# Staging and casting the background weights on GpSimd, with the second norm's gain moved to the activations

## The chip, the cores and the metric

The kernel runs on all 8 cores of one Trainium2 chip. Each core works on one of the 8 prompt sequences (2048 tokens) and on 16 of the 128 decoding sequences (128 tokens), with all weights read by every core. The metric is the device time in microseconds of the slowest core. The profile is of that core, core 0.

## The reference

One layer of a hybrid decoder trunk, then a last norm. A short convolution and an S5 state-space group run side by side, and a SwiGLU follows:

```python
xn = rms_norm(x, norm_mix)
b_g, c_g, xc, u = split(xn @ w_in)                    # 4 x 512 columns
conv_out = b_g * causal_depthwise_conv3(c_g * xc)
ssm_out  = GLU(Re(C h_t) + D * u_t),  h_t = Lbar h_{t-1} + Bbar u_t
x  = x + concat(conv_out, ssm_out) @ w_out
hn = rms_norm(x, norm_ffn)
x  = x + (silu(hn @ w_gate) * (hn @ w_up)) @ w_down   # d_ff = 2816
y  = rms_norm(x, norm_final)
```

`rms_norm(x, g)` is x divided by its root mean square, times the gain g per column. The outputs are y for prompt and sample tokens and the new convolution and state caches.

## The kernel before

The Python program emits instructions engine by engine in the order in which it runs: `E(eng, fn, reads, writes)` appends one instruction to that engine's list, and works out from the buffers read and written which semaphores it waits for. Every engine then runs its own list strictly in that order. "pe" is TensorE, "act" ScalarE, "dve" VectorE, "pool" GpSimd, and "sp" SyncE, which issues most DMAs. DMAs that GpSimd issues stand in the POOL list, between its computing instructions.

The program has three parts. First come loads of small parameters and `prep_part1` (L436), which builds the state-space tables: short VectorE operations on 128x16 tiles, then on GpSimd six memsets of 128x512 (L469 to L474), then eight VectorE copies into the cleared tiles (L478 to L481), and then seven steps of a complex product on VectorE (`cmul`, L431 to L434), with TensorE transposes (L493) and ScalarE copies (L498) beside them. The second part is block "s", the 128 sample tokens: `load_h0` (TensorE L614), a norm with transposes (`norm_transpose`, L717), the 16 tiles of the input projection (TensorE L780), the rest of the tables (`prep_part3`), convolution and state space, the output projection (L1001) and the SwiGLU (L1021, L1037). The third part is four blocks "p" of 512 prompt tokens each.

All large weights arrive as float32 and are used as bfloat16. In block "s" each weight tile goes through `stage_cast` (L320): SP loads it into one of three staging buffers STG (L328), ScalarE or VectorE casts it (L334, L336) or casts it and multiplies it by the norm's gain per input row (L340 is eight ScalarE instructions of 128x128, L343 one VectorE instruction of 128x1024). The cast tile is then stored by GpSimd's queue to a scratch tensor in DRAM (L368), from where every block reads it back (L371). The tiles of w_in are cast this way where they are used, always on ScalarE. All others are background jobs: 16 tiles of w_out (128x512, 256 KB in float32), 22 tile pairs of w_gate and w_up (128x1024 each, 512 KB each) and 44 tiles of w_down (128x512). They wait in the list `bg`, and `E` pops one job after every third ScalarE or VectorE instruction that it emits. So their loads, casts and stores stand interleaved with part one and with block "s", from `prep_part1` on. `bg_flush` ahead of the output projection emits what is left.

```python
if bg and not bg_state["busy"] and eng in ("act", "dve"):
    bg_state["n"] += 1
    if bg_state["n"] % BG_EVERY == 0:          # BG_EVERY = 3
        bg_state["busy"] = True
        bg.pop(0)()
```

`norm_transpose` is called twice in every block. For each 128 tokens VectorE scales the rows into XN (L719), TensorE transposes XN in eight 128x128 pieces into two PSUM banks (L726), and ScalarE copies each bank of 128x512 out (L729). The second call, with DST = HT, feeds the SwiGLU, whose weights before already hold the gain G2C.

Of the kernel before, what the change touches and what calls it, by code (L numbers as in the profile page):

```python
# [140 lines left out]
def build_nc():  # L141
# [24 lines left out]
    wg_d = dt_in("wg", [D, DFF]).ap()  # L166
    wu_d = dt_in("wu", [D, DFF]).ap()
# [16 lines left out]
    with ExitStack() as st, nc.allow_non_contiguous_dma(reason="small param layouts"):  # L184
        P = Prog(nc, st)
# [489 lines left out]
        def wo_reqs():  # L675
            return [(("wo", k, half), (lambda t, k=k, half=half: [(
                t[:, :], wout_d[k * 128:(k + 1) * 128, half * 512:(half + 1) * 512], None)]),
                wout_s[k, :, half * 512:(half + 1) * 512]) for half in range(2) for k in range(8)]

        def gu_reqs():  # L680
            return [(f, (lambda t, f=f: [
                (t[:, 0, :, :], wg_d[:, f * 128:(f + 1) * 128].rearrange("(k p) c -> p k c", p=128), G2C[:, :]),
                (t[:, 1, :, :], wu_d[:, f * 128:(f + 1) * 128].rearrange("(k p) c -> p k c", p=128), G2C[:, :])]),
                wgu_s[f, :, :, :, :]) for f in range(NF)]

        def wd_reqs():
            return [(("wd", f, half), (lambda t, f=f, half=half: [(
                t[:, :], wd_d[f * 128:(f + 1) * 128, half * 512:(half + 1) * 512], None)]),
                wd_s[f, :, half * 512:(half + 1) * 512]) for half in range(2) for f in range(NF)]

        for rq in wo_reqs():
            bg.append(lambda rq=rq: r_w.get(True, *rq))
        for rq in gu_reqs():
            bg.append(lambda rq=rq: r_gu.get(True, *rq))
        for rq in wd_reqs():
            bg.append(lambda rq=rq: r_w.get(True, *rq))

        handover([b_cst], [b_tmp])
        prep_part1()
# [16 lines left out]
        def norm_transpose(nt, DST, b_dst, colbase):  # L716
            rmsnorm_stats_all(nt, colbase)  # L717
            for t in range(nt):
                E("dve", lambda e, t=t: e.tensor_scalar(  # L719
                    out=XN[:], in0=XB[:, t, :], scalar1=SS[:, colbase + t:colbase + t + 1], scalar2=None,  # L720
                    op0=ALU.mult), reads=[b_xb[t], b_ss], writes=[b_xn])
                for hh in range(2):
                    bk, bb = next_bank()
                    for kk in range(4):
                        k = hh * 4 + kk
                        E("pe", lambda e, bk=bk, kk=kk, k=k: e.matmul(  # L726
                            bk[:, kk * 128:(kk + 1) * 128], lhsT=XN[:, k * 128:(k + 1) * 128], rhs=identb[:, :],
                            start=True, stop=True), reads=[b_xn, b_identb], writes=[bb], signal=(kk == 3))
# [9 lines left out]
        def do_block(kind, bi):  # L738
# [378 lines left out]
```

How the kernel before makes its waits and increments, by code:

```python
                def body(e):  # L120
                    for waits, fn, inc in self.ops[engname]:
                        for k, v in waits:
                            if k in self.final_chans:
                                v = self.final_chans[k].count
                            e.wait_ge(self.sem[k], v)
                        ins = fn(e)
                        if inc is not None:
                            ins.then_inc(self.sem[inc[0]], inc[1])
                    for en, ch in self.finals:
                        if en == engname and ch.count > 0:
                            e.wait_ge(self.sem[ch.key], ch.count)
```

## Time and profile before

| | us |
|---|---|
| median of the 2 runs | 1737.89 |
| lowest and highest run | 1726.39 and 1749.40 |
| the profiled execution, its own time | 1719.97 |
| its span, core 0 (first to last instruction) | 1718.4 |
| spans of the 8 cores | 1710.3 to 1718.4 |

Outside the span lie 1.6 us. In the rows below, times are microseconds from the span's start, and the last number of a group's row is the mean in nanoseconds. A row of the timeline gives start, duration, engine, line, operation, output and input, a count, and in brackets how long the engine had been idle and which instruction ended that.

### The profile page before, as it was taken

The numbers are of one execution on the slowest core, as the hardware profiler recorded it, in microseconds if no ns is written. First come the engines' busy times: TensorE is split into PE (matmuls) and PEld (weight loads), VectorE is DVE, ScalarE is ACT, GpSimd is POOL, SyncE is SP. The second block draws the span as 40 slices with busy tenths as digits, with TensorE's granted clock in tenths as the row PEclk, the third lists the DMA queues.
The fourth block names the chain that finished last, engine by engine and source line by source line (L and its number), as shares of the span: only waits on it lengthen the run. The fifth ranks groups of instructions, "written<-read, shape, count | busy, mean of one in ns | idle before, by whom it ended". The sixth has DMA issues, their size and how long they took to land.

```text
span 1718.4 us, 22886 instructions; the slowest of 8 cores (1710.3 to 1718.4 us)
## 1 busy us (share of the span) xinstructions
PE 1017.4 (59%) x7740; PEld 573.8 (33%) x7740; DVE 511.2 (30%) x1068; ACT 397.1 (23%) x855; POOL 75.6 (4%) x141
## 2 busy tenths in 40 slices
PE   0112242042656527699746969927769965576993
PEld 0112131012442305444332734414634423263441
DVE  0244411216410277211117321124621112722211
ACT  0134424252220310321120231021132112023101
POOL 0120012211000000000000000000000000000000
PEclk9998555555677658899966979967879986788997
DMA  3478955770166311234342124431124433202442
GB/s 33 113 227 265 272 178 183 235 221 15 49 207 188 105 31 44 68 123 140 106 142 57 58 85 151 141 134 58 43 68 143 139 112 115 74 11 95 150 142 89
DMA packets 169266, 206.70 MB, mean 120 GB/s; under 512 B 28478, under 2 KB 128350, under 8 KB 169088
## 3 DMA queue, kind: packets, MB, share of 16 engines
q1 hardware_dynamic: 159184, 172.38, 34.1%
q0 software_dynamic: 9968, 32.86, 4.9%
q8 instruction: 64, 1.05, 0.2%
q14 instruction: 50, 0.41, 0.1%
HBM read 172.34 MB, written 32.85 MB: 119 GB/s over the span
## 4 chain that ended last, share of the span: by engine, by line
PE 48%; DMA 18%; DVE 15%; ACT 9%; issue 5%; SPq 4%; DVEq 1%; POOL 0%; ACTq 0%; POOLq 0%
PE bank L1021 19%; PE bank L1037 9%; PE bank L780 4%; DMA STG<-wg 4%; PE bank L1001 3%; PE bank L939 3%; PE bank L950 3%; ACT XN L708 3%; DMA STG<-w_in 2%; DVE L2T L842 2%; DMA STG<-wd 2%; DMA STG<-wu 2%; DMA RGU<-wgu_s 2%; PE bank L726 2%; DMA XB<-xp 2%
## 5 line engine op out<-in xcount | busy, mean ns | idle before, releaser
L1021 PE MATMUL bank<-SETUPT,RGU 128*128 128x512 bf16 (+1 forms) x1760 | 344.9, 363 | 23.6 <-DMA RGU<-wgu_s 17.6
L780 PE MATMUL bank<-ARENA,RWIN 128*128 128x512 bf16 (+1 forms) x640 | 176.8, 418 | 166.8 <-DVE L2T L842 94.0
L1021 PEld LDWEIGHTS bank<-SETUPT,RGU 128*128 128x128 bf16 x1760 | 168.3, 104 | 199.3 <-issue 39.4
L1037 PE MATMUL bank<-RW,ARENA 128*128 128x512 bf16 x748 | 171.4, 387 | 7.7 <-DMA RW<-wd_s 7.7
L780 PEld LDWEIGHTS bank<-ARENA,RWIN 128*128 128x128 bf16 x640 | 69.5, 112 | 272.1 <-issue 233.0
L1027 DVE TENSOR_TENSOR ARENA<-bank,SETUPT 128x512 bf16<-128x512 f32 (+1 forms) x110 | 67.3, 612 | 310.9 <-PE bank L1021 282.5
L726 PE MATMUL bank<-identb,XN 128*128 128x128 bf16 x272 | 34.4, 306 | 184.9 <-DVE XN L719 177.0
L708 ACT ACTIVATE XN<-XB 128x1024 bf16<-128x1024 f32 x51 | 53.9, 1056 | 312.7 <-DVE SS L706 294.6
L1025 ACT ACTIVATE SETUPT<-bank 128x512 f32<-128x512 f32 (+1 forms) x110 | 58.6, 533 | 278.5 <-PE bank L1021 277.5
L1037 PEld LDWEIGHTS bank<-RW,ARENA 128*128 128x128 bf16 x748 | 73.3, 98 | 104.9 <-issue 21.6
L493 PE MATMUL bank<-identf,SETUPT 128*128 128x128 f32 x128 | 29.8, 427 | 121.1 <-DVE SETUPT L434 59.6
L726 PEld LDWEIGHTS bank<-identb,XN 128*128 128x128 bf16 x272 | 26.3, 138 | 194.7 <-issue 194.7
L340 ACT ACTIVATE RGU<-STG,G2C 128x128 bf16<-128x128 f32 x176 | 53.8, 388 | 70.8 <-DMA STG<-wg 70.8
L1043 DVE TENSOR_TENSOR XB<-bank,XB 128x512 f32<-128x512 f32 x34 | 21.3, 684 | 162.0 <-PE bank L1037 162.0
L493 PEld LDWEIGHTS bank<-identf,SETUPT 128*128 128x128 f32 x128 | 27.8, 329 | 123.0 <-issue 123.0
L1001 PE MATMUL bank<-RW,ARENA 128*128 128x512 bf16 x272 | 62.8, 389 | 4.7 <-DVE ARENA L989 1.8
L867 ACT CAST ZB<-L2T 128x256 bf16<-128x256 f32 x32 | 13.1, 409 | 214.3 <-DVE L2T L865 188.8
L939 PE MATMUL bank<-UB,KT 128*128 128x64 bf16 (+1 forms) x560 | 58.4, 275 | 0.0
L939 PEld LDWEIGHTS bank<-UB,KT 128*128 128x128 bf16 x560 | 55.4, 115 | 2.5 <-issue 0.3
L1057 POOL DMA_DIRECT2D yp<-SETUPT x16 | 8.6, 536 | 986.5 <-DVE SETUPT L1050 978.8
L343 DVE TENSOR_TENSOR RGU<-STG,G2C 128x1024 bf16<-128x1024 f32 x22 | 27.0, 1226 | 71.3 <-DMA STG<-wu 71.2
L340 ACT ACTIVATE RWIN<-STG,G1C 128x128 bf16<-128x128 f32 x128 | 40.2, 389 | 29.0 <-DMA STG<-w_in 28.0
(197 smaller groups left out, 974.2 us busy)
## 6 DMA issues: line engine op xcount, KB each, us to landing
RGU<-wgu_s SPq DMA_DIRECT2D x110, 512.0 KB, 3.4
RW<-wd_s SPq DMA_DIRECT2D x220, 128.0 KB, 2.2
RWIN<-win_s SPq DMA_DIRECT2D x64, 256.0 KB, 2.7
STG<-wg SPq DMA_DIRECT2D x22, 512.0 KB, 7.6
STG<-wu SPq DMA_DIRECT2D x22, 512.0 KB, 6.7
wgu_s<-RGU POOLq DMA_DIRECT2D x22, 512.0 KB, 7.4
STG<-wd SPq DMA_DIRECT2D x44, 256.0 KB, 4.3
RW<-wout_s SPq DMA_DIRECT2D x80, 128.0 KB, 2.7
```

The source lines that it names most:

```text
L340: E("act", lambda e, k=k: e.mul(out=dst_ap[:, k, :], in_=view[:, k, :], mul=gain[:, k:k + 1]), reads=rd, writes=([kbufs[k]] if kbufs is no ...
L493: E("pe", lambda e, b_=b_, src=src, j=j: e.matmul(b_[:, j * 128:(j + 1) * 128], lhsT=src[:, 4 * j:4 * j + 4, :].rearrange("p k c -> p (k c)"),
L708: E("act", lambda e, t=t: e.activation(out=XN[:], in_=XB[:, t, :], func=AF.Square, accum_out=SS[:, colbase + t:colbase + t + 1]), reads=[b ...
L726: E("pe", lambda e, bk=bk, kk=kk, k=k: e.matmul(bk[:, kk * 128:(kk + 1) * 128], lhsT=XN[:, k * 128:(k + 1) * 128], rhs=identb[:, :], start ...
L780: E("pe", lambda e, bk=bk, wt=wt, k=k: e.matmul(bk[:, 0:NT], lhsT=wt[:, k, :], rhs=XT[:, k, 0:NT], start=(k == 0), stop=(k == 7)), reads=[ ...
L939: E("pe", lambda e, bk=bk, j=j, tau=tau, s=s: e.matmul(bk[:, s:NT:8], lhsT=KT[:, j, tau, :], rhs=UB[:, j, s - tau:NT:8], start=False, stop ...
L950: E("pe", lambda e, bk=bk, k=k, pr=pr, s=s, ri=ri, last=last: e.matmul(bk[32 * k:32 * k + 32, s:NT:8], lhsT=CH[:, pr, s, ri, :], rhs=zsrc( ...
L1001: E("pe", lambda e, bk=bk, wt=wt, k=k, t=t: e.matmul(bk[:, :], lhsT=MIX[:, k, t * 128:(t + 1) * 128], rhs=wt[:, :], start=(k == 0), stop=( ...
L1021: E("pe", lambda e, bk=bk, wt=wt, gi=gi, k=k: e.matmul(bk[:, 0:NT], lhsT=wt[:, gi, k, :], rhs=HT[:, k, 0:NT], start=(k == 0), stop=(k == 7 ...
L1025: E("act", lambda e, bg=bg, si=si: e.activation(out=SIL[si][:, 0:NT], in_=bg[:, 0:NT], func=AF.Silu), reads=[bbg], writes=[b_sil[si]])
L1027: E("dve", lambda e, bu=bu, si=si, f=f: e.tensor_tensor(out=ACT_[:, f * 512:f * 512 + NT], in0=bu[:, 0:NT], in1=SIL[si][:, 0:NT], op=ALU.m ...
L1037: E("pe", lambda e, bk=bk, wt=wt, f=f, t=t: e.matmul(bk[:, :], lhsT=ACT_[:, f * 512 + t * 128:f * 512 + (t + 1) * 128], rhs=wt[:, :], star ...
```

## The change

The background jobs leave the list `bg` and are emitted in one piece, right ahead of `prep_part1`, all on GpSimd. Each job has one part (w_out, w_down) or two (w_gate and w_up): 16 + 44 + 44 = 104 parts. Per part GpSimd issues the load into one of two staging buffers (laid into columns of ARENA that block "s" does not use, in rows of 128 elements, that is 512 bytes), casts it itself (`tensor_copy`), and after a job's last part issues the store to scratch. The load of the next part is issued ahead of the cast of this one. `bg_flush` is gone. The gain of the second norm is no longer multiplied into w_gate and w_up; the second `norm_transpose` multiplies it in when it empties PSUM, with eight ScalarE instructions of 128x128 per 128 tokens in place of two copies of 128x512. The tiles of w_in are staged as before.

```diff
         def gu_reqs():
             return [(f, (lambda t, f=f: [
-                (t[:, 0, :, :], wg_d[...], G2C[:, :]),
-                (t[:, 1, :, :], wu_d[...], G2C[:, :])]),
+                (t[:, 0, :, :], wg_d[...], None),
+                (t[:, 1, :, :], wu_d[...], None)]),
...
-        for rq in wo_reqs():
-            bg.append(lambda rq=rq: r_w.get(True, *rq))
-        for rq in gu_reqs():
-            bg.append(lambda rq=rq: r_gu.get(True, *rq))
-        for rq in wd_reqs():
-            bg.append(lambda rq=rq: r_w.get(True, *rq))
+        AR3 = ARENA[:, 0:4096].rearrange("p (r c) -> p r c", c=256)
+        bgst = [AR3[:, 0:8, 64:192], AR3[:, 8:16, 64:192]]
...
+        def bg_load(q):
+            ji, pi = bg_parts[q]
+            src_ap = bg_src(ji, pi)
+            i = q % 2
...
+                view = bgst[i][:, 0:src_ap.shape[1] // 128, :]
+                src_ap = src_ap.rearrange("p (a c) -> p a c", c=128)
+            E("pool", lambda e: e.dma_start(out=view, in_=src_ap), writes=[b_bgst[i]], chan=bgst_ch[i])
+            return view
+        views = {}
+        views[0] = bg_load(0)
+        for q in range(len(bg_parts)):
+            if q + 1 < len(bg_parts):
+                views[q + 1] = bg_load(q + 1)
...
+            E("pool", lambda e, dst_ap=dst_ap, view=view: e.tensor_copy(out=dst_ap, in_=view),
+              reads=[b_bgst[q % 2]], writes=stream.b[si])
+            last_part = (pi == (1 if stream is r_gu else 0))
+            if last_part:
...
+                E("pool", lambda e, sap=sap, t=t: e.dma_start(out=sap, in_=t[:]), reads=stream.b[si], writes=[sbuf],
+                  chan=stream.sch[si])
 
         handover([b_cst], [b_tmp])
         prep_part1()
...
+                    else:
+                        for kk in range(4):
+                            k = hh * 4 + kk
+                            E("act", lambda e, bk=bk, kk=kk, k=k, t=t: e.mul(
+                                out=DST[:, k, t * 128:(t + 1) * 128], in_=bk[:, kk * 128:(kk + 1) * 128],
+                                mul=gain[:, k:k + 1]), reads=[bb, b_G], writes=[b_dst])
...
                 if bi == 0:
+                    handover(b_bgst, mixer_bufs + b_actf)
...
-            if first:
-                bg_flush()
...
-            norm_transpose(nt, HT, b_ht, 4)
+            norm_transpose(nt, HT, b_ht, 4, gain=G2C)
```

The list of GpSimd around the six memsets of `prep_part1`, before. The stores of w_out stand ahead of them and one behind; SETUPT is the tile that holds the tables:

```order
L368 DMA wout_s<-RW 128x512 [waits sem_act]
L368 DMA wout_s<-RW 128x512 [waits sem_dve]
L368 DMA wout_s<-RW 128x512 [waits sem_act]
L469 MEMSET SETUPT 128x512
L470 MEMSET SETUPT 128x512 [waits sem_pool]
L471 MEMSET SETUPT 128x512
L472 MEMSET SETUPT 128x512 [waits sem_pool]
L474 MEMSET SETUPT 128x512
L474 MEMSET SETUPT 128x512 [waits sem_pool]
L368 DMA wout_s<-RW 128x512 [waits sem_dve]
```

The same place in the changed kernel: the last parts of w_down come first, loads at L725, casts at L745, stores at L751 (ARENA is the staging buffer, ch36 and ch37 are the semaphores of its two loads):

```order
L725 DMA ARENA<-wd 128x4x128
L745 CAST RW<-ARENA 128x512 [waits sem_ch36,sem_ch34]
L751 DMA wd_s<-RW 128x512 [waits sem_pool]
L745 CAST RW<-ARENA 128x512 [waits sem_ch37,sem_ch35]
L751 DMA wd_s<-RW 128x512 [waits sem_pool]
L469 MEMSET SETUPT 128x512
L470 MEMSET SETUPT 128x512 [waits sem_pool]
L471 MEMSET SETUPT 128x512
L472 MEMSET SETUPT 128x512 [waits sem_pool]
L474 MEMSET SETUPT 128x512
L474 MEMSET SETUPT 128x512 [waits sem_pool]
L368 DMA win_s<-RWIN 128x1024 [waits sem_act] x16
```

The memsets moved behind all 104 parts, and the stores of w_in behind both.

The list of VectorE from the first copy that needs the memsets, before:

```order
L478 COPY SETUPT<-SETUPT 64x16x16 [waits sem_dve,sem_pool]
L479 COPY SETUPT<-SETUPT 64x16x16 [waits sem_pool]
L480 COPY SETUPT<-SETUPT 64x16x16 [waits sem_dve]
L336 CAST RW<-STG 128x512 [waits sem_ch9,sem_ch33]
L481 TENSOR_SCALAR SETUPT<-SETUPT 64x16x16
...
L431 TENSOR_TENSOR SETUPT<-SETUPT,L1R 128x512 [waits sem_dve]
L343 TENSOR_TENSOR RGU<-STG,G2C 128x1024 [waits sem_ch10]
L431 TENSOR_TENSOR SETUPT<-SETUPT,L1I 128x512 [waits sem_dve] x2
L431 TENSOR_TENSOR SETUPT<-SETUPT,L1R 128x512 [waits sem_dve]
L343 TENSOR_TENSOR RGU<-STG,G2C 128x1024 [waits sem_ch9]
L433 TENSOR_TENSOR SETUPT<-SETUPT 128x512 [waits sem_dve,sem_pool]
```

and after:

```order
L478 COPY SETUPT<-SETUPT 64x16x16 [waits sem_dve,sem_pool]
L479 COPY SETUPT<-SETUPT 64x16x16 [waits sem_pool]
L480 COPY SETUPT<-SETUPT 64x16x16 [waits sem_dve]
L481 TENSOR_SCALAR SETUPT<-SETUPT 64x16x16
...
L431 TENSOR_TENSOR SETUPT<-SETUPT,L1R 128x512 [waits sem_dve]
L431 TENSOR_TENSOR SETUPT<-SETUPT,L1I 128x512 [waits sem_dve] x2
L431 TENSOR_TENSOR SETUPT<-SETUPT,L1R 128x512 [waits sem_dve]
L433 TENSOR_TENSOR SETUPT<-SETUPT 128x512 [waits sem_dve,sem_pool]
```

The casts that waited for a load (ch8 to ch10) left VectorE's list; the wait for GpSimd at the first copy stayed.

ScalarE at the second norm of a prompt block, before and after, for the first two banks:

```order
L729 CAST SETUPT<-bank 128x4x128 [waits sem_pe]
L729 CAST SETUPT<-bank 128x4x128 [waits sem_pe,sem_act] x7
```

```order
L792 ACTIVATE SETUPT<-bank,G2C 128x128 [waits sem_pe]
L792 ACTIVATE SETUPT<-bank,G2C 128x128 [waits sem_act] x3
L792 ACTIVATE SETUPT<-bank,G2C 128x128 [waits sem_pe,sem_act]
L792 ACTIVATE SETUPT<-bank,G2C 128x128 [waits sem_act] x3
```

Eight copies became 32 multiplications, each waiting for the one before it on the same engine.

## Rows read from the trace of the kernel before

**Rows 1.** Busy time by stretch: TensorE, its weight loads, VectorE, ScalarE, GpSimd; clock, DMA share, GB/s.

```profile
core 0: us, PE busy (x) PEld busy (x) DVE busy (x) ACT busy (x) POOL busy (x), PEclk, DMA share, GB/s
97.00:240.00 143.00, 29.77 (x128) 27.76 (x128) 60.96 (x92) 63.24 (x194) 17.75 (x34) 0.74 0.86 256
265.00:388.00 123.00, 33.66 (x384) 15.78 (x384) 17.47 (x61) 52.79 (x156) 27.63 (x51) 0.50 0.71 219
```

**Rows 2.** The chain that ended last, whole run: start, duration, what; samples of the first 390 us.

```profile
116.50 8.89 DMA STG<-wg
...
332.82 4.03 DMA STG<-wd
364.44 6.17 DMA STG<-w_in
```

**Rows 3.** GpSimd's timeline, 0 to 480 us.

```profile
1.05 0.20 POOL L254 MEMSET ones<- 128x128 f32 x1 [0.36 <-POOLq L142]
...
1.83 0.29 POOL L258 CAST identb<-identf 128x128 bf16<-128x128 f32 x1
...
97.18 0.54 POOL L469 MEMSET SETUPT<- 128x512 f32 x1
97.84 0.52 POOL L470 MEMSET SETUPT<- 128x512 f32 x1
```

**Rows 4.** GpSimd's groups by line and shape, whole run.

```profile
L368 POOL DMA_DIRECT2D wd_s<-RW x44 | 24.3, 552 | 102.4 <-ACT RWIN L340 28.7 <-DVE RW L336 18.9 <-DVE SS L706 16.1
...
L978 POOL DMA_DIRECT2D res<-XB x1 | 0.5, 494 | 58.4 <-DVE XB L975 58.4
```

**Rows 5.** DMA issues, whole run: tile, queue, count, KB each, median us from issue to landing.

```profile
STG<-wg SPq DMA_DIRECT2D x22, 512.0 KB, 7.6
STG<-wd SPq DMA_DIRECT2D x44, 256.0 KB, 4.3
...
STG<-w_in SPq DMA_DIRECT2D x16, 512.0 KB, 5.6
...
STG<-wglu SPq DMA_DIRECT2D x4, 256.0 KB, 3.7
XB<-xs SPq DMA_DIRECT2D x1, 512.0 KB, 4.3
```

**Rows 6.** DMA queues from 103 to 232 us: packets, MB, share of 16 engines.

```profile
q1 hardware_dynamic: 43851, 22.34, 65.6%
q0 software_dynamic: 3072, 11.14, 21.5%
```

**Rows 7.** VectorE's timeline, 96 to 262 us.

```profile
98.47 0.51 DVE L478 COPY SETUPT<-SETUPT 64x256 f32<-64x256 f32 x1 [3.54 <-POOL SETUPT L470]
...
129.95 0.69 DVE L433 TENSOR_TENSOR SETUPT<-SETUPT 128x512 f32<-128x512 f32 x1 [0.17 <-DVE SETUPT L431]
136.39 1.23 DVE L343 TENSOR_TENSOR RGU<-STG,G2C 128x1024 bf16<-128x1024 f32 x1 [5.75 <-DMA STG<-wu]
```

**Rows 8.** TensorE's timeline, 228 to 400 us.

```profile
240.29 6.98 PE L614 MATMUL bank<-identf,XB 16*128 16x16 f32 x32 [22.14 <-DMA XB<-h0r]
```

**Rows 9.** ScalarE's timeline, 228 to 412 us.

```profile
367.08 2.44 ACT L340 ACTIVATE RWIN<-STG,G1C 128x128 bf16<-128x128 f32 x8 [2.57 <-DMA STG<-w_in]
...
385.26 2.44 ACT L340 ACTIVATE RWIN<-STG,G1C 128x128 bf16<-128x128 f32 x8
...
407.01 1.28 ACT L586 CAST KT<-bank 32x128 bf16<-32x128 f32 x4
```

**Rows 10.** ScalarE's groups by line and shape, whole run.

```profile
L340 ACT ACTIVATE RWIN<-STG,G1C 128x128 bf16<-128x128 f32 x128 | 40.2, 389 | 29.0 <-DMA STG<-w_in 28.0 <-DMA win_s<-RWIN 1.0
...
L586 ACT CAST KT<-bank 32x128 bf16<-32x128 f32 x28 | 7.2, 256 | 2.3 <-ACT KT L586 0.4
```

**Rows 11.** All engines' timeline at the second norm of one prompt block, 985 to 1018 us.

```profile
1001.20 1.26 ACT L729 CAST SETUPT<-bank 128x512 bf16<-128x512 f32 x2 [1.96 <-PE bank L726]
...
1008.72 9.52 PE L1021 MATMUL bank<-SETUPT,RGU 128*128 128x512 bf16 x31 [1.12 <-ACT SETUPT L729]
```

More of the change, by code:

```diff
@@ L681, in gu_reqs @@
             return [(f, (lambda t, f=f: [
-                (t[:, 0, :, :], wg_d[:, f * 128:(f + 1) * 128].rearrange("(k p) c -> p k c", p=128), G2C[:, :]),
-                (t[:, 1, :, :], wu_d[:, f * 128:(f + 1) * 128].rearrange("(k p) c -> p k c", p=128), G2C[:, :])]),
+                (t[:, 0, :, :], wg_d[:, f * 128:(f + 1) * 128].rearrange("(k p) c -> p k c", p=128), None),
+                (t[:, 1, :, :], wu_d[:, f * 128:(f + 1) * 128].rearrange("(k p) c -> p k c", p=128), None)]),
                 wgu_s[f, :, :, :, :]) for f in range(NF)]
@@ L689, in wd_reqs @@
                 wd_s[f, :, half * 512:(half + 1) * 512]) for half in range(2) for f in range(NF)]
-        for rq in wo_reqs():
-            bg.append(lambda rq=rq: r_w.get(True, *rq))
-        for rq in gu_reqs():
-            bg.append(lambda rq=rq: r_gu.get(True, *rq))
-        for rq in wd_reqs():
-            bg.append(lambda rq=rq: r_w.get(True, *rq))
+        AR3 = ARENA[:, 0:4096].rearrange("p (r c) -> p r c", c=256)
+        bgst = [AR3[:, 0:8, 64:192], AR3[:, 8:16, 64:192]]
+        b_bgst = [Buf("bgst0"), Buf("bgst1")]
@@ new lines, in build_nc @@
+        bgst_ch = [P.chan(), P.chan()]
+        bg_jobs = []
+        for key, pf, sap in wo_reqs():
+            bg_jobs.append((r_w, key, sap, pf))
+        for key, pf, sap in gu_reqs():
+            bg_jobs.append((r_gu, key, sap, pf))
+        for key, pf, sap in wd_reqs():
+            bg_jobs.append((r_w, key, sap, pf))
+        bg_parts = []
+        for ji, (stream, key, sap, pf) in enumerate(bg_jobs):
+            class _T:
+                pass
+            nparts = 2 if stream is r_gu else 1
+            for pi in range(nparts):
+                bg_parts.append((ji, pi))
@@ new lines, in build_nc, with bg_src @@
+        bg_slot = {}
+        def bg_src(ji, pi):
+            stream, key, sap, pf = bg_jobs[ji]
+            t = stream.t[0]
+            return pf(t)[pi][1]
+        def bg_load(q):
+            ji, pi = bg_parts[q]
+            src_ap = bg_src(ji, pi)
+            i = q % 2
+            if len(src_ap.shape) == 3:
+                view = bgst[i]
+            else:
[3 more added lines that the diff above has]
+            return view
@@ new lines, in build_nc @@
+        views = {}
[3 more added lines that the diff above has]
+                views[q + 1] = bg_load(q + 1)
+            ji, pi = bg_parts[q]
+            stream, key, sap, pf = bg_jobs[ji]
+            if pi == 0:
+                si = stream.i % stream.n
+                stream.i += 1
+                bg_slot[ji] = si
+            si = bg_slot[ji]
+            t = stream.t[si]
+            dst_ap = pf(t)[pi][0]
+            view = views.pop(q)
+            if len(dst_ap.shape) == 2:
+                dst_ap = dst_ap.rearrange("p (a c) -> p a c", c=128)
+            E("pool", lambda e, dst_ap=dst_ap, view=view: e.tensor_copy(out=dst_ap, in_=view),
+              reads=[b_bgst[q % 2]], writes=stream.b[si])
+            last_part = (pi == (1 if stream is r_gu else 0))
+            if last_part:
+                sbuf = Buf("scr_%s_%s" % (stream.name, key))
+                scr_bufs[(stream.name, key)] = sbuf
+                E("pool", lambda e, sap=sap, t=t: e.dma_start(out=sap, in_=t[:]), reads=stream.b[si], writes=[sbuf],
+                  chan=stream.sch[si])
@@ L714, in rmsnorm_stats_all, with norm_transpose @@
             E("dve", lambda e: e.reciprocal(out=cols, in_=cols), reads=[b_ss], writes=[b_ss])
-        def norm_transpose(nt, DST, b_dst, colbase):
+        def norm_transpose(nt, DST, b_dst, colbase, gain=None):
             rmsnorm_stats_all(nt, colbase)
@@ L728, in norm_transpose @@
                             start=True, stop=True), reads=[b_xn, b_identb], writes=[bb], signal=(kk == 3))
-                    E("act", lambda e, bk=bk, hh=hh, t=t: e.copy(
-                        out=DST[:, hh * 4:hh * 4 + 4, t * 128:(t + 1) * 128],
-                        in_=bk[:, :].rearrange("p (k c) -> p k c", k=4)), reads=[bb], writes=[b_dst])
+                    if gain is None:
+                        E("act", lambda e, bk=bk, hh=hh, t=t: e.copy(
+                            out=DST[:, hh * 4:hh * 4 + 4, t * 128:(t + 1) * 128],
+                            in_=bk[:, :].rearrange("p (k c) -> p k c", k=4)), reads=[bb], writes=[b_dst])
+                    else:
+                        for kk in range(4):
[3 more added lines that the diff above has]
+                                mul=gain[:, k:k + 1]), reads=[bb, b_G], writes=[b_dst])
         blocks = [("s", 0)] + [("p", i) for i in range(4)]
```

## The prediction

> **What bounds the kernel now.** I read the busy time by stretch first. From 97 to 240 us VectorE works 61 of 143 us, ScalarE 63, TensorE 30, while the DMA engines are 0.86 busy; from 265 to 388 us it is 17, 53 and 34 of 123 us at a DMA share of 0.71 [rows 1]. No computing engine bounds these 266 us. The chain of waits says what does: it runs from load to load of the staging buffers, first of w_gate and w_up, then of w_down and w_in [rows 2]. VectorE's timeline shows how. A 0.69 us step of the tables stands behind a cast of 1.23 us, and that cast had waited 5.75 us for its load [rows 7]. The tables need none of this; they only stand in the same list. What to see is that the setup and block "s" are stretched by background weights, and that the six memsets at 97.18 us [rows 3] release the copies at 98.47 us [rows 7], from which all later work of VectorE hangs.
>
> **The change, part by part.** The casts and their waits leave VectorE and ScalarE. But all 104 parts now stand in GpSimd's list ahead of the memsets, and the copy at L478 still waits for GpSimd. Behind that copy stand, on VectorE, the rest of the tables and all of block "s"; TensorE's transposes, ScalarE's copies and the casts of w_in wait for those in turn. So the tables and block "s" begin after the last background part. Three terms follow: how late the memsets are, how much shorter the way behind them is, and the second norm.
>
> *Term 1, the memsets.* GpSimd begins at about 2.1 us, after the cast of the identity [rows 3]. With two staging buffers, load q+2 can be issued only after cast q and the store behind it, and cast q+2 waits for it to land. So two parts take cast + store + landing.
>
> The cast: 128x128 took 0.29 us on GpSimd [rows 3]. A memset grew from 0.20 us at 128 columns to 0.54 us at 512 [rows 3], that is 0.88 ns a column; with this slope a cast takes 0.63 us at 512 columns and 1.08 us at 1024. If all 0.29 us scaled with the columns, it would be 1.16 and 2.3 us. I take 0.75 and 1.35 us, nearer to the lower end, since the memset is the only row of GpSimd that shows a slope.
>
> The store: 0.55 us to issue [rows 4] and about 0.1 us of waiting for the own cast, as between the memsets [rows 3]: 0.65 us, on every second part for w_gate and w_up.
>
> The landing: 256 KB of w_down took 4.3 us on SP's queue with three in flight; 512 KB took 5.6 us (w_in) to 7.6 us (w_gate) [rows 5]. All loads now run in pieces of 512 bytes, those of w_out and w_down with 512 pieces, those of w_gate and w_up with 1024, and GpSimd writes them. Its issue of 16 rows took 0.49 us and of 128 rows 0.55 us [rows 4]; that slope, 0.06 us for 112 pieces, gives 0.74 and 1.0 us for 512 and 1024 pieces. I take landings of 4.5 us, a little above w_down, and 6.7 us, in the middle between w_in and w_gate, both from the start of the issue.
>
> Two 512-column parts: 0.75 + 0.65 + 4.5 + 0.1 = 6.0 us, 3.0 each, times 60 = 180 us. Two 1024-column parts: 1.35 + 0.33 + 6.7 + 0.1 = 8.5 us, 4.25 each, times 44 = 187 us. With 2.1 us of start and 4.5 us for the first landing the memsets begin at 374 us in place of 97, 277 us later.
>
> Bounds. Below: the DMA engines cannot move this faster than their busy time. 43851 pieces, nearly all of 512 bytes, took 65.6% of 16 engines over 129 us, 31 ns each, and the stores 444 engine-us for 11.1 MB [rows 6]; 38.8 MB of loads and 19.4 MB of stores then need 147 + 48 = 195 us. GpSimd's own work asks for more: 60 x (0.6 + 0.75 + 0.65) + 44 x (0.8 + 1.35 + 0.33) = 229 us, with loads issued near the price of a store. Above: if the issue scaled with the pieces from 0.55 us at 128, it would take 2.2 and 4.4 us, and GpSimd itself would be the limit: 60 x (2.2 + 0.75 + 0.65) + 44 x (4.4 + 1.35 + 0.33) = 484 us.
>
> *Term 2, the way behind the memsets.* From memset to TensorE's L614 it is 97.18 to 240.29 us, 143 us [rows 3, 8]. Without casts in between: 5 us of copies, seven steps of six operations of 0.69 us with a gap of about 0.1 us each, 0.17 us where one needs its forerunner [rows 7] (4.85 us a step, 34 us in all), and 2 us until the last transpose: 41 us. That saves 102 us. From L614 to the first tile of w_in nothing changes. The 16 tiles of w_in take the stretch from 265 to 388 us [rows 1]. After the last background load, ScalarE did seven tiles from 367.08 to 385.26 us, 2.6 us each [rows 9]; 16 of them and 2 us for a late TensorE are 43 us in place of 123. That saves 80 us. From 388 us on no background load is left in either kernel. Together 182 us. The same 182 us could be smaller by 20 if the loads of w_in, three in flight, land late.
>
> *Term 3, the second norm.* In a prompt block ScalarE starts emptying PSUM at 1001.20 us and the SwiGLU's first matmul runs at 1008.72 us, 7.5 us [rows 11]; in this time VectorE and TensorE set the pace, and ScalarE's 1.26 us per 128 tokens were hidden. Now ScalarE has 32 instructions of 128x128. One such with a gain column takes 0.389 us [rows 10]. Each waits for the one before it, and four that did so took 1.28 us [rows 9] at 0.256 us each [rows 10], which leaves 0.085 us between two. So 32 x 0.474 = 15.2 us, 7.7 more, times 4 blocks is 31 us; block "s" with 8 instructions pays 2.5 us. Nothing hides it, because the first matmul reads all of HT. If they overlapped as the casts of w_in do (2.44 us for eight [rows 9]), it would be 9.8 us, 2.3 more, 11 us in all. I take 34 us: the list has the wait.
>
> Sum: 277 - 182 + 34 = +129 us, on the profiled execution's 1719.97 us 1849 us. The median of the two runs stands 18 us higher; on it the time is 1867 us, and that is my forecast, slower. A measurement of this kernel tells about 2% from no change.
>
> **The rivals.**
>
> *GpSimd is never held up by its loads* (the other side: not slower). If a load lands before its buffer is wanted, GpSimd's own work of 229 us is all that counts; the memsets come at 236 us, and the sum is 139 - 182 + 34 = -9 us, 1729 us on the median, no change. The point from which it decides is a landing of 2.5 us for 256 KB and 3.2 us for 512 KB. Against it: even four loads of w_glu on nearly idle queues took 3.7 us, and one of 512 KB 4.3 us [rows 5]. With a norm at its lower price it would be faster by 32 us, hardly 2%. The Trainium skill, "DMA: Bandwidth & Descriptors", section "Anatomy of one DMA — SWDGE (gpsimd) path", fits a DMA from GpSimd by 2.0 us plus its bytes over 436 GB/s; by that estimate the landings are 2.6 and 3.2 us, and the sum would be this rival's. The two rows named here are longer than the fit, so this trace does not bear it out for loads with all eight cores at work.
>
> *Writing the pieces is the limit.* At 2.2 and 4.4 us an issue the memsets come at 491 us: 394 - 182 + 34 = +246 us, 1984 us. For it: no row shows GpSimd issuing more than 128 pieces. Against it: the slope from 16 to 128 rows is slight [rows 4]. The Trainium skill says the same in that section: generation is small, and many descriptors can be emitted before the added cost shows. No run here has shown it at 1024 pieces; by that rule the issue stays near 0.55 us and the forecast falls by some 16 us.
>
> *The change does what it says*, and the casts run beside the setup. Then only terms 2 and 3 count, and at best it is -182 + 34 = -148 us, 1590 us on the median, less any wait of the last projection for its weights. For it: the staging buffers do lie beside block "s" in ARENA. Against it: the order of GpSimd's list, and the semaphore at L478.
>
> **How the numbers follow.** The forecast's mechanism gets 0.72, GpSimd's own work as the limit 0.10, the pieces 0.16, the change as it says 0.02. Landings between 3.5 and 5.5 us (256 KB) and 5.2 and 8 us (512 KB) move the likeliest case between 1805 and 1925 us. The range for 8 in 10 reaches on the low side towards the rival without a wait, 1765 us, and on the high side to the rival with slow pieces, 1985 us. Faster by over 2%: 0.04 (the last rival, and a part of the first). Within 2%: 0.10 (the rest of the first, and the quickest end of the forecast). Slower: 0.86.
>
> **What would show it.** Right: VectorE idle for over 250 us ahead of L478, released by GpSimd's memset, which begins near 374 us; casts on GpSimd that wait for the loads of w_gate and w_down; some 43 us for 16 tiles of w_in; 15 us from the first activation of the second norm to the SwiGLU's first matmul. Wrong: a memset before 300 us, or GpSimd's issues at L725 of over 2 us, or a way from memset to L614 that is longer than 50 us.

## The result and the profile after

The changed kernel takes 1851.5 us, median of 11 runs, against 1735.2 us for the kernel before on the same chip; the ratio is 1.071 with a 95% interval of 1.066 to 1.077. Medians are over all runs; the ratios leave out the runs in which the cores of one or both dies show a lower granted clock, and of the profiles below only that of e9_two_marks, at 1709.0 us, is from such a run. Below, a difference of two ratios is turned into time with 1738 us, the first median of the kernel before. The profiled execution of the changed kernel took 1860.1 us, its slowest core, core 3, a span of 1858.5 us, 140.1 us more than the 1718.4 us of core 0 before. The clock is not what differs: from the first norm of the first prompt block to the end TensorE's mean granted clock is 0.84 before and 0.83 after, and that stretch is 25 us longer, about what the norm takes.

| | before | after | difference | predicted |
|---|---|---|---|---|
| first memset of `prep_part1` | 97.2 us | 385.0 us | +287.8 | +277 |
| memset to end of the w_in casts | 290.5 us | 114.8 us | -175.7 | -182 |
| second norm, five blocks | | | about +30 | +34 |
| everything else | | | about -2 | 0 |

First GpSimd's timeline of the changed kernel (start, duration, what, idle time before it and its releaser): a stall among the w_out parts, and the last parts before the memsets. The last row answers to [rows 3].

```profile
25.47 0.75 POOL L725 DMA_DIRECT2D ARENA<-wout  x1
45.84 0.61 POOL L745 CAST RW<-ARENA 128x512 bf16<-128x512 f32 x1 [19.61 <-DMA ARENA<-wout]
...
381.85 0.56 POOL L751 DMA_DIRECT2D wd_s<-RW  x1 [0.57 <-POOL RW L745]
383.25 0.61 POOL L745 CAST RW<-ARENA 128x512 bf16<-128x512 f32 x1 [0.84 <-DMA ARENA<-wd]
384.43 0.56 POOL L751 DMA_DIRECT2D wd_s<-RW  x1 [0.57 <-POOL RW L745]
384.98 0.54 POOL L469 MEMSET SETUPT<- 128x512 f32 x1
```

The memsets stand directly behind the last store of a part. What they hold up is one row of the page's costliest groups (busy time, mean ns of one, then the idle time in front and its releaser):

```profile
L478 DVE COPY SETUPT<-SETUPT 64x256 f32<-64x256 f32 x2 | 0.8, 398 | 265.9 <-POOL SETUPT L470 265.8
```

VectorE stood still for 265.8 us where the same copy had waited 3.54 us [rows 7]. TensorE, ScalarE and the way behind the memsets, on the same timeline:

```profile
425.97 4.39 PE L614 MATMUL bank<-identf,XB 16*128 16x16 f32 x32
...
448.49 7.11 ACT L340 ACTIVATE RWIN<-STG,G1C 128x128 bf16<-128x128 f32 x24
...
497.38 2.44 ACT L340 ACTIVATE RWIN<-STG,G1C 128x128 bf16<-128x128 f32 x8 [3.23 <-DMA STG<-w_in]
```

From the memset to L614 it is 41.0 us (143 before, [rows 3, 8]); the 16 w_in tiles are cast from 448.5 to 499.8 us. GpSimd's own groups, by line and shape, say what a part costs:

```profile
L745 POOL CAST RGU<-ARENA 128x1024 bf16<-128x1024 f32 x44 | 45.9, 1043 | 48.6 <-DMA ARENA<-wu 46.8 <-DMA ARENA<-wg 1.7
L745 POOL CAST RW<-ARENA 128x512 bf16<-128x512 f32 x60 | 37.0, 616 | 58.5 <-DMA ARENA<-wout 51.7 <-DMA ARENA<-wd 5.4 <-issue 0.3
L725 POOL DMA_DIRECT2D ARENA<-wd x44 | 32.9, 748 | 1.8 <-issue 0.9 <-POOL RGU L745 0.8
L751 POOL DMA_DIRECT2D wd_s<-RW x44 | 24.5, 558 | 26.0 <-POOL RW L745 25.0 <-issue 1.0
L725 POOL DMA_DIRECT2D ARENA<-wu x22 | 19.7, 894 | 1.5 <-issue 1.5
```

Last the loads (tile, queue, count, KB each, median us from issue to landing):

```profile
ARENA<-wg POOLq DMA_DIRECT2D x22, 512.0 KB, 5.5
...
ARENA<-wd POOLq DMA_DIRECT2D x44, 256.0 KB, 3.2
STG<-w_in SPq DMA_DIRECT2D x16, 512.0 KB, 6.7
```

Read together, the 104 parts have three limits, not one. The 16 w_out parts end at 95 us, with two stalls of 19.6 and 16.1 us in them. The 44 w_gate and w_up parts take 3.9 us each, and 46.8 us of waiting for w_up shows that two staging buffers pace them. The 44 w_down parts take 2.65 us each and wait only 5.4 us for loads: 0.62 of cast, 0.57 of waiting for that cast, 0.56 of store and 0.75 of the next load's issue are 2.5 us of GpSimd's own.

### The profile page after: what moved, and what is told of

The parts are those of the page before. It is cut to its first block, busy times and chain, and to the rows that moved or that the text cites. A ratio compares the mean times of both kernels' runs of the same rounds, so it can differ in the third digit from the quotient of the medians.

```text
span 1858.5 us, 22740 instructions; the slowest of 8 cores (1836.1 to 1858.5 us)
## 1 busy us (share of the span) xinstructions
PE 1005.8 (54%) x7740; PEld 565.7 (30%) x7740; DVE 481.6 (26%) x1019; ACT 354.6 (19%) x748; POOL 243.2 (13%) x349
## 4 chain that ended last, share of the span: by engine, by line
PE 43%; DMA 20%; DVE 14%; ACT 8%; issue 7%; POOL 6%; DVEq 1%; SPq 0%; ACTq 0%; POOLq 0%
PE bank L1083 18%; PE bank L1099 8%; DMA ARENA<-wu 6%; DMA ARENA<-wout 4%; PE bank L844 4%; PE bank L1063 3%; PE bank L1003 3%; ACT SETUPT L792 3%; PE bank L1014 3%; ACT XN L764 2%; DVE SETUPT L431 2%; DMA ARENA<-wd 2%; DVE L2T L906 2%; DMA RGU<-wgu_s 1%; DMA XB<-xp 1%
## 5 line engine op out<-in xcount | busy, mean ns | idle before, releaser
L844 PE MATMUL bank<-ARENA,RWIN 128*128 128x512 bf16 (+1 forms) x640 | 172.7, 413 | 115.2 <-DVE L2T L906 94.4
L493 PE MATMUL bank<-identf,SETUPT 128*128 128x128 f32 x128 | 23.1, 355 | 308.1 <-DVE SETUPT L480 295.0
L493 PEld LDWEIGHTS bank<-identf,SETUPT 128*128 128x128 f32 x128 | 21.5, 262 | 309.6 <-issue 309.6
L478 DVE COPY SETUPT<-SETUPT 64x256 f32<-64x256 f32 x2 | 0.8, 398 | 265.9 <-POOL SETUPT L470 265.8
L498 ACT CAST BLT<-bank 128x512 bf16<-128x512 f32 x16 | 9.4, 586 | 307.7 <-PE bank L493 307.7
L792 ACT ACTIVATE SETUPT<-bank,G2C 128x128 bf16<-128x128 f32 x136 | 50.0, 367 | 22.3 <-PE bank L782 9.9
```

Of the source, the lines that this page charges most:

```text
L493: E("pe", lambda e, b_=b_, src=src, j=j: e.matmul(b_[:, j * 128:(j + 1) * 128], lhsT=src[:, 4 * j:4 * j + 4, :].rearrange("p k c -> p (k c)"),
L792: E("act", lambda e, bk=bk, kk=kk, k=k, t=t: e.mul(out=DST[:, k, t * 128:(t + 1) * 128], in_=bk[:, kk * 128:(kk + 1) * 128], mul=gain[:, k ...
L844: E("pe", lambda e, bk=bk, wt=wt, k=k: e.matmul(bk[:, 0:NT], lhsT=wt[:, k, :], rhs=XT[:, k, 0:NT], start=(k == 0), stop=(k == 7)), reads=[ ...
```

## The experiments

Theory: the order of GpSimd's list holds up the setup, and the second norm pays for its gain. Rival theories are named with each run.

| run | ratio to before | 95% interval |
|---|---|---|
| changed kernel | 1.071 | 1.066 to 1.077 |
| e1_memsets_first | 1.042 | 1.036 to 1.047 |
| e2_no_gain | 1.055 | 1.049 to 1.062 |
| e3_three_buffers | 1.034 | 1.028 to 1.041 |
| e4_repair | 0.989 | 0.985 to 0.994 |
| e5_own_ring | 0.958 | 0.953 to 0.964 |
| e6_ring_split | 0.956 | 0.952 to 0.961 |
| e7_gain_only | 1.016 | 1.011 to 1.022 |
| e8_after_params | 1.094 | 1.084 to 1.103 |
| e9_two_marks | 0.946 | 0.940 to 0.951 |
| e10_two_marks_third | 0.943 | 0.933 to 0.954 |

**The six memsets ahead of the parts.**

```diff
+        prep_memsets()          # BDR, NBDI, CHN[0], CHN[1]
         views = {}
         views[0] = bg_load(0)
```

> The six memsets of the setup stand ahead of the 104 parts in GpSimd's list; the stores of w_in still stand behind them. Theory (the order of GpSimd's list holds the setup): VectorE no longer waits some 266 us at L478, the tables are done and TensorE's L614 comes near 165 us instead of 426, three tiles of w_in are cast, and the fourth waits until GpSimd reaches the first store of w_in at about 385 us. The last tile of w_in ends near 430 us instead of 500, and the time falls by 60 to 75 us, to some 1780. Rival (the background work is too slow on GpSimd wherever the memsets stand, so block s waits for its weights all the same): the time falls by less than 15 us.

The ratio falls by 0.030, 52 us, below what was expected, though the two intervals leave some 13 us either way. The setup did what the theory says: the last w_in tile ends at 429 us, 430 expected. VectorE's waits (engine, line, releaser, us in total, times, longest) show what holds it until then:

```profile
DVE ZN L962 <- PE bank L869: 229.9, 1, 229.9
```

The wait at L478 is gone, and a wait of 229.9 us stands further down the same program. The stores of the cast w_in tiles are GpSimd's too, behind the parts, and the fourth tile needs the first one's buffer. The order of the list is shown to be the cause; one move only carries the wait to the next consumer. What fell short lies behind w_in: from the second norm of block "s" to the first norm of the first prompt block it is 106.7 us in this profile and 99.4 us in that of the changed kernel, and why is not shown.

**The norm without its gain.**

```diff
-            norm_transpose(nt, HT, b_ht, 4, gain=G2C)
+            norm_transpose(nt, HT, b_ht, 4)
```

> The second norm empties PSUM with two copies of 128x512 again; the gain of norm_ffn is left out altogether. Theory: 32 self-waiting activations cost 7 us per prompt block and 2 us in block s, so the time falls by 28 to 32 us. Rival (ScalarE's 32 instructions are hidden behind TensorE and VectorE, and the longer block comes from the clock of TensorE or from loads): less than 10 us.

0.016 less, 28 us, as the theory has it. The intervals leave some 15 us either way; the traces are sharper. The two timelines at the second norm of the second prompt block, first of the changed kernel, then of this one:

```profile
1122.71 14.62 ACT L792 ACTIVATE SETUPT<-bank,G2C 128x128 bf16<-128x128 f32 x32 [1.97 <-PE bank L782]
...
1137.48 3.15 PE L1083 MATMUL bank<-SETUPT,RGU 128*128 128x512 bf16 x7 [8.38 <-ACT SETUPT L792]
```

```profile
1113.68 1.26 ACT L786 CAST SETUPT<-bank 128x512 bf16<-128x512 f32 x2 [1.96 <-PE bank L782]
...
1121.20 9.01 PE L1083 MATMUL bank<-SETUPT,RGU 128*128 128x512 bf16 x28 [1.12 <-ACT SETUPT L786]
```

From ScalarE's first instruction to the SwiGLU's first matmul it is 14.8 us with the gain and 7.5 us without, the figure of [rows 11].

**The gain moved, nothing else.** The kernel before, with its interleaved casts, and only the gain taken from the casts to the norm:

```diff
-                (t[:, 0, :, :], wg_d[...], G2C[:, :]),
+                (t[:, 0, :, :], wg_d[...], None),
...
-            norm_transpose(nt, HT, b_ht, 4)
+            norm_transpose(nt, HT, b_ht, 4, gain=G2C)
```

> The kernel before, with only the gain moved: the casts of w_gate and w_up without it (one ScalarE copy of 1024 columns in place of eight multiplies, a VectorE copy in place of a multiply), still in the interleaved background of ScalarE and VectorE, and the second norm with eight multiplies a tile as in the changed kernel. Theory (the background is paced by its loads, ScalarE waiting 70.8 us for STG<-wg against 53.8 us of multiplies, so that cheaper casts give back 0 to 15 us; the norm costs 28 to 32): 13 to 32 us slower than before, ratio 1.007 to 1.018. Rival (the 22 tiles with eight multiplies each lie on the path of the prep phase; a copy of 1024 columns in place of them saves some 45 us of ScalarE): not slower, ratio 0.985 to 1.0.

1.016, 28 us slower, from the other side the same price. ScalarE's group for the w_gate tiles in this run:

```profile
L334 ACT CAST RGU<-STG 128x1024 bf16<-128x1024 f32 x22 | 23.0, 1044 | 104.3 <-DMA STG<-wg 104.3
```

The copies cost 23.0 us where the multiplies had cost 53.8, and the wait for the loads grew from 70.8 to 104.3 us: what the casts lost in work they spent waiting. The rival is out.

**A third staging buffer.**

```diff
-        bgst = [AR3[:, 0:8, 64:192], AR3[:, 8:16, 64:192]]
+        bgst = [..., ..., XB[:, 3, :].rearrange("p (r c) -> p r c", c=128)]
...
-            if q + 1 < len(bg_parts):
+            if q + 2 < len(bg_parts):
```

> A third staging buffer (a token tile of XB that block s does not use), two loads ahead of the cast. Theory (two buffers make the parts of w_gate and w_up wait for their landing): a part of w_gate or w_up takes 3.0 to 3.2 us instead of 3.9, one of w_down 2.5 instead of 2.65; the memsets begin 35 to 45 us earlier, near 345 us, and the time falls by as much. Rival (the DMA engines or the memory, shared by eight cores, set the pace): landings grow with three in flight, and the time falls by less than 10 us.

0.037 less, 64 us, more than expected. The memsets begin at 306.85 us, 78 us earlier. Loads of w_up now land after 6.5 to 6.8 us in place of 5.4, so landings grow, as the rival has it, but the casts hardly wait for them. The third buffer lies in XB and has groups of its own:

```profile
L746 POOL CAST RGU<-ARENA 128x1024 bf16<-128x1024 f32 x29 | 30.3, 1045 | 7.3 <-DMA ARENA<-wg 3.8 <-DMA ARENA<-wu 3.4
L746 POOL CAST RGU<-XB 128x1024 bf16<-128x1024 f32 x15 | 15.7, 1045 | 5.6 <-DMA XB<-wu 5.2 <-DMA XB<-wg 0.4
L746 POOL CAST RW<-ARENA 128x512 bf16<-128x512 f32 x41 | 25.5, 621 | 20.3 <-DMA ARENA<-wout 20.3
```

The waits of the w_gate and w_up casts fall from 48.6 to 12.9 us. So with two buffers the landing is on the path, not the DMA engines' throughput. The surplus over the expectation is w_out, whose stalls on core 3, the slowest in both profiles, fall from 51.7 to 21.5 us, 1.2 us of it for loads into XB. How much of this the second load ahead gives back is less sure: in the changed kernel these stalls are 50 to 52 us on four cores and 33 to 37 us on the other four, in this run 21 to 24 us on all eight.

**The parts wait for the small parameter loads.** This asks for the cause of the stalls in w_out.

```diff
             E("pool", lambda e: e.dma_start(out=view, in_=src_ap),
+              reads=[b_par, b_cst, b_osc] if q == 0 else [],
               writes=[b_bgst[i]], chan=bgst_ch[i])
```

> The changed kernel, with the first load of a part made to wait until the small parameter loads on SP (the B, C and step tables and the cache) have landed. Theory (the two waits of 16 to 20 us for w_out loads, in which no queue shows traffic, come from w_out loads and element-wise parameter loads holding each other up): GpSimd starts its parts some 12 us later, the 16 w_out parts then take about 3 us each, no wait for a w_out load is above 8 us, the memsets begin 25 to 40 us earlier than 385 us, and the time falls by 20 to 40 us against the changed kernel. Rival (the stall has nothing to do with the parameter loads; eight cores reading the same weights, or the first loads of a run, are slow in any case): the waits stay and the memsets begin 5 to 15 us later, time unchanged or up to 15 us more.

A miss: 0.022 more, 39 us slower, where 20 to 40 us faster were expected. The memsets begin at 421 us, 36 us later. GpSimd's first load, a cast behind it, and SP's queue in the meantime:

```profile
73.66 1.72 POOL L725 DMA_DIRECT2D ARENA<-wout  x2 [71.53 <-DMA OSC<-cc]
78.12 0.61 POOL L746 CAST RW<-ARENA 128x512 bf16<-128x512 f32 x1 [2.74 <-DMA ARENA<-wout]
```

```profile
23.42 11.46 SPq L283 DMA_DIRECT2D LDT<-ldt  x1
34.92 0.66 SPq L286 DMA_DIRECT2D BR<-br  x1
35.63 9.37 SPq L289 DMA_DIRECT2D BI<-bi  x1
45.04 18.37 SPq L308 DMA_DIRECT2D SETUPT<-cr  x16
```

Two things are shown. Once the parameter loads have landed, no w_out load is waited for longer than 2.74 us on this core and 4.8 us on any, so the stalls belong to that stretch; whether the parameter loads make them or something else of the first 70 us is not separated. And SP needs over 70 us for these loads on this core and its neighbour with no load of a weight beside them, 11.46 us for one issue of 4 KB, so w_out is not needed for that. The step that failed is the start: I had taken the landing of the first tables, 12 us, for that of all parameters. The other six cores of this run reach the loads of w_glu, the next in SP's list, at 53 to 55 us, as all eight do in the kernel before (52 to 54). In the changed kernel it is 61 to 63 us on four cores, so the parts beside them cost some 8 us, and 78 to 81 us on the other four, the same four whose w_out stalls add up to 50 to 52 us. Why some cores take this much longer, with single issues of 7 to 16 us, stays open.

**Everything small off GpSimd's list, or ahead of the parts.**

```diff
+        prep_memsets()          # the six, and KT
...
-                    E("pool", lambda e: e.dma_start(out=scratch_ap, in_=t[:]), ...
+                    E("act", lambda e: e.dma_start(out=scratch_ap, in_=t[:]), ...
...
-            V(lambda e: e.memset(K0F, 0.0), "pool")
+            V(lambda e: e.memset(K0F, 0.0))
```

The memsets of CHN in `prep_part3` go to VectorE as well, and the stores of convs, res and ims to SP.

> As the first, and all other work of block s leaves GpSimd's list: the stores of w_in go to ScalarE's queue, the memsets of the second table part to VectorE (one, of KT, goes ahead of the parts), two state stores to SP. Theory: nothing in block s waits for GpSimd but the weights themselves. w_in ends near 240 us, the output projection waits for the RW buffers, which the parts of w_down use until about 390 us, and block s ends near 510 us instead of 698: the time falls by 170 to 200 us, to some 1660. Rival (GpSimd's casts hold VectorE back, or the loads of both kinds crowd each other): the tables and w_in stretch and the parts end later than 420 us, and the time falls by less than 130 us.

0.082 less, 143 us, and 1.1% faster than the kernel before: less than the theory's 170, more than the rival's 130. TensorE reaches the h0 transposes at 163 us. TensorE's longest wait is the one that was foreseen, but it ends later:

```profile
PE bank L1068 <- DMA RW<-wout_s: 98.5, 10, 84.7
```

The output projection of block "s" reads w_out through the ring RW, whose buffers the w_down parts were still using until 435 us, where 390 were expected. The rival named this sign, parts that end later than 420 us, and its cause is there in part: the loads of both kinds crowd each other. The waits of the casts for w_up grow from 46.8 to 78.6 us, w_in lands after 10.6 us in place of 6.7, and its last tile ends at 263 us in place of the expected 240:

```profile
L749 POOL CAST RGU<-ARENA 128x1024 bf16<-128x1024 f32 x44 | 46.9, 1067 | 84.4 <-DMA ARENA<-wu 78.6 <-DMA ARENA<-wg 5.8
```

```profile
STG<-w_in SPq DMA_DIRECT2D x16, 512.0 KB, 10.6
```

**A ring of their own for the w_down parts.**

```diff
+        r_bd.t = [XB[:, 3, i * 256:(i + 1) * 256].bitcast(BF16) for i in range(4)]
...
-            bg_jobs.append((r_w, key, sap, pf))      # w_down
+            bg_jobs.append((r_bd, key, sap, pf))
```

> e4_repair, with the w_down parts cast into four slots of their own (bf16 slots in the fourth block of XB, which holds nothing until the first prompt block), so that the loads of the stored w_out for block s no longer wait for the ring RW that the w_down parts fill. In e4_repair TensorE waited 85 us at the output projection of block s for those loads (98.5 us in all at that line). Theory (the end of the parts on GpSimd, not the size of their work, is what was waited for, and most of the 85 us is work of block s that can run beside the w_down parts): the wait falls below 15 us, block s ends when the last w_down part is stored, and the time falls by 60 to 90 us against e4_repair, to about 1640 us (ratio to the kernel before 0.93 to 0.96). Rival (the parts are needed by the next line anyway, so that the wait only moves to the down projection of block s): less than 25 us, ratio above 0.975.

0.031 less, 54 us with some 12 us either way, a little under the expected 60. The same wait, in this kernel:

```profile
PE bank L1078 <- DMA RW<-wout_s: 14.7, 7, 8.5
```

**The gain on two engines**, in two steps:

```diff
+                    elif hh == 1:
+                        E("dve", lambda e, ...: e.tensor_tensor(out=DST[:, 4:8, ...], in0=bk[...],
+                            in1=gain[:, 4:8].unsqueeze(2).to_broadcast([128, 4, 128]), op=ALU.mult),
+                          reads=[bb, b_G], writes=[b_dst])       # e9: writes=[b_ht2]
```

> e5_own_ring, with the gain of the second norm shared by two engines: four ScalarE multiplies on the first bank of a tile as now, and one VectorE multiply of 128x512 with the gain broadcast on the second bank. Theory (the norm is paced by ScalarE's eight multiplies a tile at 0.37 us and more; VectorE has room between its 0.75 us scalings): 4 to 7 us a prompt block less, 16 to 28 us in all, ratio 0.01 to 0.016 below e5_own_ring. Rival (VectorE's scaling of the next tile now waits behind its multiply, so that the pace is VectorE's): under 8 us.

0.002 less, not to be told from nothing. The theory that two engines would share the work failed here, and only half for the rival's reason. The lines below are ScalarE's for two tiles of 128 tokens in this kernel:

```profile
640.50 1.75 ACT L811 ACTIVATE SETUPT<-bank,G2C 128x128 bf16<-128x128 f32 x4 [1.97 <-PE bank L795]
644.59 1.75 ACT L811 ACTIVATE SETUPT<-bank,G2C 128x128 bf16<-128x128 f32 x4 [2.33 <-PE bank L795]
```

Four multiplies take 1.75 us, yet a tile takes 4.09: VectorE's multiply waits for ScalarE's, since both write HT, which the kernel tracks as one buffer. The scaling of the next tile does stand behind that multiply, as the rival says, but it is late because the multiply is. Two buffers for the two halves tell the two apart (the SwiGLU's matmuls then wait for both):

> e6_ring_split, with the two halves of the normed tile HT tracked as two buffers. In e6_ring_split a tile took 4.09 us, because VectorE's multiply of the second bank waited for ScalarE's four of the first (46.4 us in all): both write HT, which the kernel tracks as one buffer. Theory (that order, not the engines' work, is what was left): a tile takes 2.2 to 3.0 us, the second norm 4 to 7 us less a prompt block than in e6_ring_split, and the time falls by 14 to 28 us, to 1630 to 1645 us (ratio to the kernel before 0.937 to 0.948). Rival (the transposes on TensorE and the single buffer XN set the pace): under 8 us.

```profile
632.38 1.75 ACT L811 ACTIVATE SETUPT<-bank,G2C 128x128 bf16<-128x128 f32 x4 [1.97 <-PE bank L795]
635.05 1.75 ACT L811 ACTIVATE SETUPT<-bank,G2C 128x128 bf16<-128x128 f32 x4 [0.93 <-PE bank L795]
```

A tile takes 2.7 us, as it does in the next kernel, and 0.011, 19 us with some 13 us either way, are gone, as expected. The scaling still stands behind the multiply, so the shared buffer was the cause.

**A third staging buffer on top**, in the memory of ZB, with loads two ahead as above.

> e9_two_marks, with a third staging buffer for the parts (the memory of ZB, which holds nothing until the first prompt block) and the loads issued two ahead. In e5_own_ring GpSimd still waited 70.2 us for w_up loads, 53.3 us for w_down loads and 31.2 us for w_out loads, while the loads of w_in run beside them. Theory (a landing of 5 to 6 us is longer than the time in which the other buffer is worked off, and block s waits for the parts' end): the parts end 50 to 80 us earlier and the time falls by 25 to 60 us against e9_two_marks. Rival (the DMA engines are full in that stretch, so that landings grow by as much and w_in comes later): less than 12 us.

The last w_down store goes out at 341.97 us, 111 us earlier than in e9_two_marks (452.96). The time hardly moves: 0.002 less, inside both intervals, which leave some 21 us either way. The chain of waits from 180 to 300 us (start, duration, what) and the landing of w_in show where a part of it went:

```profile
223.97 11.26 DMA STG<-w_in
237.95 11.39 DMA STG<-w_in
252.06 12.96 DMA STG<-w_in
```

```profile
STG<-w_in SPq DMA_DIRECT2D x16, 512.0 KB, 13.4
```

w_in, which block "s" needs first, stands in the chain. With two loads of parts beside it it landed after 12.8 us in e5_own_ring and 12.4 in e6_ring_split, so the third adds about 1 us to a landing. From 100 us to the end of w_in the DMA engines are 0.93 busy, 0.83 in e6_ring_split, and the last w_in tile ends at 271 us, 258 and 260 in those two. Behind it a part is won back: from the second norm of block "s" to the first norm of the first prompt block it is 97 us, against 119 and 125. The rival was right that w_in comes later; that this takes back the whole gain is not shown, and the theory's 25 us lies at the edge of what was measured. With 1640.0 us this kernel and e9_two_marks (1645.0 us) are 5 to 6% faster than the kernel before.

## Why the prediction was right

*Direction and mechanism.* GpSimd's list holds up the setup. Of the signs that were named these came: 265.8 us of idle VectorE at L478, the memset at 385 us (374 predicted), the way to L614 of 41.0 us (41), 14.8 us to the SwiGLU's first matmul (15). Two did not: the casts waited for w_up (46.8 us) and w_out (51.7 us), hardly for w_gate (1.7 us) and w_down (5.4 us), and the w_in tiles took 51.3 us in place of 43. e1 shows the mechanism by taking the memsets out of the list, e4 by taking out the rest.

*Term 1* came out 11 us short, by errors of both signs; that 40 us too little and 29 us too much nearly cancel is luck. Too small: the 16 w_out parts, 92 us where 52 were reckoned with the first landing; the two stalls were in no row that I used, though the kernel before has the same stretch of parameter loads. They are those of core 3, the slowest; four other cores wait 15 to 19 us less for w_out. Too large: the casts (0.62 and 1.04 us for my 0.75 and 1.35; the memset's slope, which I had as the lower end, was right) and the landings (3.2 and 5.5 us for 4.5 and 6.7). A wait I put at 0.1 us measures 0.57: the store of a tile behind the cast of that tile. So the w_gate and w_up parts took 3.9 us for 4.25 and the w_down parts 2.65 for 3.0, 29 us less together. The issue of 0.75 and 0.89 us for 512 and 1024 pieces was near my slope (0.74 and 1.0), which ends the rival of slow pieces.

*The rival of GpSimd's own work* was half true. For w_down it holds, though the landing of 3.2 us is above the 2.5 that it named, since that work is 2.5 us a part and not 2.0; for w_gate and w_up it does not, since a landing of 5.5 us is above the 3.2 that it needed. The Trainium skill's fit ("DMA: Bandwidth & Descriptors", section "Anatomy of one DMA — SWDGE (gpsimd) path"), 2.0 us and the bytes over 436 GB/s, gives 2.6 and 3.2 us as an estimate; measured are 3.2 and 5.5 us, with eight cores at work.

*Term 2*: the tables as reckoned; the w_in tiles took 51.3 us for 43, most of it a misread row. The seventh of the seven tiles in [rows 9] begins at 385.26 us and ends at 387.70, so one took 2.95 us and not 2.6, and 16 with the 2 us are 49 us. The rows between its first and last, in the kernel before (one tile is x8):

```profile
370.87 4.86 ACT L340 ACTIVATE RWIN<-STG,G1C 128x128 bf16<-128x128 f32 x16 [1.34 <-DMA STG<-w_in]
375.78 2.44 ACT L340 ACTIVATE RWIN<-STG,G1C 128x128 bf16<-128x128 f32 x8
379.23 2.44 ACT L340 ACTIVATE RWIN<-STG,G1C 128x128 bf16<-128x128 f32 x8 [1.01 <-DMA win_s<-RWIN]
382.76 2.44 ACT L340 ACTIVATE RWIN<-STG,G1C 128x128 bf16<-128x128 f32 x8 [1.09 <-DMA STG<-w_in]
```

In the changed kernel ScalarE waited 6.7 us for the stores of these tiles and 4.5 us for their loads.

*Term 3*: 7.3 us a prompt block at the norm, about 7.0 from SwiGLU to SwiGLU, for 7.7; e2 and e7 both measure 28 us. On medians the change is 116 us for the +129 of the forecast, and 1867 us is 16 us above the median: the terms were 11 us short on the profiled runs, but the profiled run of after lies 9 us above its median, that of before 15 us below its own, and the first median of before, of two runs, stood 3 us above that of ten.

## What to carry over

An engine that is idle on the whole is not a free place: work moved there goes into its one list, and everything behind it that others wait for is late by the whole of it. So list first what else that engine issues (memsets, stores, ring buffers it still holds), move that ahead or elsewhere, and only then hand it the bulk; here that move (e4_repair) turned 7% slower into 1% faster, and freeing the ring and sharing the gain into 5%. When a shared tile is split between two engines, split what tracks it as well, or they take turns.

## What the hardware showed that I had not expected

VectorE is held up while GpSimd casts, with nothing between them to wait for. In the changed kernel a multiply of 128x16 takes 0.17 us, and beside casts up to 1.80:

```profile
110.61 1.80 DVE L402 TENSOR_TENSOR T<-LR 128x16 f32<-128x16 f32 x1
112.52 0.17 DVE L402 TENSOR_TENSOR T<-LI 128x16 f32<-128x16 f32 x1
...
113.43 0.18 DVE L402 TENSOR_TENSOR QR<-T,LR 128x16 f32<-128x16 f32 x1
```

```profile
110.43 0.90 POOL L725 DMA_DIRECT2D ARENA<-wu  x1 [0.52 <-issue]
111.33 1.05 POOL L745 CAST RGU<-ARENA 128x1024 bf16<-128x1024 f32 x1
112.94 0.88 POOL L725 DMA_DIRECT2D ARENA<-wg  x1 [0.57 <-POOL RGU L745]
```

The multiply ends at 112.41 us and the cast at 112.38. Another, at 107.76 us, ends with the cast of 107.73 us. The Trainium skill ("SBUF — State Buffer", section "Who interferes with whom") says that a VectorE instruction with two inputs in SBUF contends with a GpSimd instruction that reads SBUF, over a pair of ports that is an exclusive lock. These rows agree for the casts. The multiply at 110.61 us, though, began 0.72 us before the cast, while GpSimd issued a load. Such an issue does not hold one in general: a multiply at 113.43 us, inside the issue that begins at 112.94 us and lasts 0.88 us, took 0.18 us. Why the first was that long stays open. In the changed kernel this cost some 5.5 us, off the path, since VectorE waits for the memsets afterwards. In e4_repair it falls on the tables themselves, which now run beside the casts. One of their four groups, first in the changed kernel, where the casts are over by then, then in e4_repair:

```profile
L431 DVE TENSOR_TENSOR SETUPT<-SETUPT,L1I 128x512 f32<-128x512 f32 x30 | 20.8, 692 | 3.5 <-DVE SETUPT L431 0.5
```

```profile
L431 DVE TENSOR_TENSOR SETUPT<-SETUPT,L1I 128x512 f32<-128x512 f32 x30 | 27.2, 905 | 3.1
```

The four groups, 90 instructions, take 80.1 us for 62.4. No run was made on this alone.

One more: a store that waits for a cast of the same engine starts 0.57 us after the cast's end (25.0 us over 43 stores of w_down), and the same 0.57 us stands before the stores of w_out and of w_gate and w_up, so each such hand-over from GpSimd's arithmetic to its queue paid it here.
